# Weight tiles of a hybrid decoder layer staged in quarters instead of halves, with one more spare buffer for the weights that follow

**Trace summary.** The page is one execution under the profiler, slowest core; times in us unless marked ns, Lnnn a source line. Parts: engine busy times, 40 slices in busy tenths (PEclk is TensorE's granted clock), DMA queues, the critical chain, the costliest instruction groups (busy, mean ns, idle before and its releaser), DMA issues.

```text
span 1188.1 us, 23265 instructions; the slowest of 8 cores (1183.0 to 1188.1 us)
## 1 busy us (share of the span) xinstructions
PE 979.6 (82%) x10420; PEld 571.7 (48%) x10420; DVE 414.4 (35%) x806; ACT 280.6 (24%) x463; POOL 169.9 (14%) x81
## 2 busy tenths in 40 slices
PE   3689998999999999999999999866666666666764
PEld 1237776777787776777777653211111111111221
DVE  2408747557465757486773331000000000000001
ACT  2404524343425333343424321000000000000001
POOL 0004422222232232222322110000000000000000
PEclk9889999899999998999999899999999999999998
DMA  8992221112132211211115499999999999999994
GB/s 248 327 319 93 89 73 55 37 56 73 56 108 71 75 57 54 72 55 57 55 56 183 135 322 318 341 322 341 343 331 337 339 336 333 339 330 334 338 335 150
DMA packets 41346, 234.37 MB, mean 197 GB/s; under 512 B 6384, under 2 KB 6640, under 8 KB 18336
## 3 DMA queue, kind: packets, MB, share of 16 engines
q1 hardware_dynamic: 41248, 232.89, 59.3%
HBM read 232.34 MB, written 0.52 MB: 196 GB/s over the span
## 4 chain that ended last, share of the span: by engine, by line
PE 45%; DMA 42%; DVE 6%; ACT 4%; issue 1%; SPq 1%; POOL 0%; DVEq 0%; ACTq 0%; POOLq 0%
DMA c_raw<-w_ff 31%; PE bank L833 10%; PE bank L573 9%; PE bank L835 9%; PE bank L834 9%; DMA c_raw<-w_gate 6%; DMA f_raw<-w_first 4%; PE bank L923 2%; DMA w_raw<-w_tiles 2%; DVE rn L1252 1%; DVE rf L1373 1%; PE bank L770 1%; PE bank L769 1%; PE bank L619 1%; ACT w_hi L958 1%
## 5 line engine op out<-in xcount | busy, mean ns | idle before, releaser
L1510 POOL TENSOR_TENSOR w_lo<-w_raw,w_hi 128x1024 fp32r<-128x1024 f32 x68 | 164.3, 2417 | 512.7 <-ACT w_hi L958 512.7
L833 PE MATMUL bank<-x_all,w_hi 128*128 128x512 f32 x544 | 236.6, 435 | 1.0 <-POOL w_lo L1510 0.7
L923 PE MATMUL bank<-c_raw,act_op 128*64 128x512 f32 x640 | 157.8, 619 | 76.3 <-DMA c_raw<-w_ff 60.1
L835 PE MATMUL bank<-x_all,w_lo 128*128 128x512 f32 x544 | 214.9, 395 | 0.0
L834 PE MATMUL bank<-x_all,w_hi 128*128 128x512 f32 x544 | 214.4, 394 | 0.0
L923 PE MATMUL bank<-c_raw,hid 128*64 128x512 f32 x512 | 125.6, 608 | 75.2 <-DMA c_raw<-w_ff 74.9
L1454 DVE TENSOR_TENSOR h<-bank,h 128x512 f32<-128x512 f32 x4 | 2.8, 692 | 402.8 <-PE bank L923 402.6
L923 PEld LDWEIGHTS bank<-c_raw,act_op 128*64 128x64 f32 x640 | 43.6, 139 | 186.1 <-DMA c_raw<-w_ff 91.2
L833 PEld LDWEIGHTS bank<-x_all,w_hi 128*128 128x128 f32 x544 | 103.2, 190 | 44.4 <-issue 20.2
L923 PEld LDWEIGHTS bank<-c_raw,hid 128*64 128x64 f32 x512 | 36.9, 137 | 163.3 <-issue 162.7
L835 PEld LDWEIGHTS bank<-x_all,w_lo 128*128 128x128 f32 x544 | 103.1, 190 | 22.9
(11 more groups left out here) (262 smaller groups left out, 1182.9 us busy)
## 6 DMA issues: line engine op xcount, KB each, us to landing
c_raw<-w_ff SPq DMA_DIRECT2D x128, 1024.0 KB, 33.9
w_raw<-w_tiles SPq DMA_DIRECT2D x68, 512.0 KB, 3.9
f_raw<-w_first SPq DMA_DIRECT2D x16, 1104.0 KB, 24.2
c_raw<-w_out SPq DMA_DIRECT2D x16, 1024.0 KB, 10.5
c_raw<-w_gate SPq DMA_DIRECT2D x16, 1024.0 KB, 34.4
x_raw<-xT SPq DMA_DIRECT2D x8, 512.0 KB, 21.8
c_raw<-w_ple SPq DMA_DIRECT2D x2, 1024.0 KB, 15.8
cst<-consts SPq DMA_DIRECT2D x1, 1320.0 KB, 29.7
```

The costliest lines, as they stand in the source:

```text
L833: mm(acc[g % 2][:, :], wh, x_all[:, kt, 0, :], start=kt == 0, stop=False)
L835: last = mm(acc[g % 2][:, :], wl, x_all[:, kt, 0, :], start=False, stop=kt == KT - 1)
L923: last = mm(bank[pair + j][ph, :], a, c_raw[q % RING][:, f], start=q in starts, stop=q in ends, skip_group_check=True)
L1510: G.tensor_tensor(w_lo[:, n % 2, :, :], w_raw[:, n % 3, :, :], w_hi[:, n % 2, :, :].bitcast(F32), ALU.subtract).then_inc(sg("w_split"), 1)
```

**Timings so far.**

| | value |
|---|---|
| time, median of 3 runs | 1191.93 us (1188.25 to 1192.18) |
| profiled execution: its own time | 1189.91 us |
| profiled execution: span of the slowest core | 1188.1 us |
| spans of the 8 cores | 1183.0 to 1188.1 us |
| TensorE busy | 979.6 us (82%) |
| VectorE, ScalarE, GpSimd busy | 414.4, 280.6, 169.9 us |
| DMA | 234.37 MB, mean 197 GB/s |
| chain that ended last | PE 45%, DMA 42%, DVE 6%, ACT 4% |

**Task.**

```python
D_MODEL, SEQ, DEPTH, D_RWKV, D_FF, D_PLE = 2048, 512, 1, 1024, 8192, 256

u = rmsnorm(h, norm_mix[i])
z = u @ w_in[i]                        # the projection whose weight tiles the diff restages
z_rw, z_fox = z[..., :N_SHIFT], z[..., N_SHIFT:]
z_prev = jnp.pad(z_rw, ((0, 0), (1, 0), (0, 0)))[:, :-1]
z_rw = z_rw + (z_prev - z_rw) * mu_shift[i]
y_rw = rwkv7_mixer(z_rw, ...)          # a recurrence over all tokens, 16 heads of 64
fq, fk, fv, ff = jnp.split(z_fox, FOX_SPLITS, axis=-1)
y_fox = fox_mixer(fq, fk, fv, ff + b_f[i], q_norm[i], k_norm[i])   # attention with forgetting
h = h + jnp.concatenate([y_rw, y_fox], axis=-1) @ w_out[i]
u = rmsnorm(h, norm_mlp[i])
h = h + jnp.square(jax.nn.relu(u @ w_ff1[i])) @ w_ff2[i]
gate = jax.nn.sigmoid(rmsnorm(h, norm_ple[i]) @ w_ple_gate[i])
h = h + gate * (p[i] @ w_ple_proj[i])
return rmsnorm(h, norm_final)
```

**Change tried.** Quarters for halves, and the room given to a third spare buffer.

A unit is now 4 row blocks of a tile instead of 8 (136 units instead of 68). There are four raw buffers and three split ones, each of half the size, and the room that this leaves holds a third spare chunk; the weight tiles' space then holds two chunks, so the ring keeps 19. The last two tiles alternate by quarters. The issue points of the early chunks, and the points at which the queue waits for the features, are renumbered in quarters.

```diff
--- before.py
+++ after.py
@@ -56,12 +56,14 @@
     for _kind in ("fk", "fv"):
         TILES[TILES.index(None)] = (_kind, _i)
 NT = len(TILES)
-UK = KT // 2
+UK = KT // 4
+RAW, SPLIT = 4, 3
 HOOKS = KT
 
 
-UNITS = [(g, a) for g in range(NT - 2) for a in range(2)] + [(g, a) for a in range(2) for g in (NT - 2, NT - 1)]
-TILE_DONE = {g: UNITS.index((g, 1)) + 1 for g in range(NT)}
+UNITS = [(g, a) for g in range(NT - 2) for a in range(KT // UK)] + [(g, a) for a in range(KT // UK) for g in (NT - 2, NT - 1)]
+NU = len(UNITS)
+TILE_DONE = {g: UNITS.index((g, KT // UK - 1)) + 1 for g in range(NT)}
 
 
 
@@ -269,11 +271,11 @@
 
     x_raw = sb("x_raw", [P, KT, 2, T], [x_at])[:, :, 1, :]
     w_at = top[0]
-    w_raw = sb("w_raw", [P, 3, UK, P], top)
-    w_hi = sb("w_hi", [P, 2, UK, P], top, F32R)
-    w_lo = sb("w_lo", [P, 2, UK, P], top, F32R)
+    w_raw = sb("w_raw", [P, RAW, UK, P], top)
+    w_hi = sb("w_hi", [P, SPLIT, UK, P], top, F32R)
+    w_lo = sb("w_lo", [P, SPLIT, UK, P], top, F32R)
     spare_at = top[0]
-    SPARE = 2
+    SPARE = 3
     top[0] += SPARE * D * 4
     work = top[0]
 
@@ -361,9 +363,9 @@
     assert alg + 3 * D * 4 <= end_alg
     X_SLOTS = range(len(slots), len(slots) + KT // 2)
     slots += [x_at + n * D * 4 for n in range(KT // 2)]
-    W_SLOTS = range(len(slots), len(slots) + 3)
-    slots += [w_at + n * D * 4 for n in range(3)]
-    assert w_at + 3 * D * 4 <= spare_at
+    W_SLOTS = range(len(slots), len(slots) + 2)
+    slots += [w_at + n * D * 4 for n in range(2)]
+    assert w_at + 2 * D * 4 <= spare_at
     RING = len(slots)
     c_raw = [sb(f"c_raw{n}", [P, D], [a]) for n, a in enumerate(slots)]
 
@@ -498,24 +500,24 @@
                 sp.dma_start(c_raw[q % RING][:, :], chunks[q][3]).then_inc(sg(landed(q)[0]), 16)
 
 
-            for n in range(2 * NT):
-                if n - 2 > 0:
-                    sp.wait_ge(sg("w_split"), n - 2)
+            for n in range(NU):
+                if n - RAW + 1 > 0:
+                    sp.wait_ge(sg("w_split"), n - RAW + 1)
                 tile, a = UNITS[n]
-                sp.dma_start(w_raw[:, n % 3, :, :], w_tiles[tile, :, a * UK:(a + 1) * UK, :]).then_inc(sg(f"w_landed{n % 3}"), 16)
+                sp.dma_start(w_raw[:, n % RAW, :, :], w_tiles[tile, :, a * UK:(a + 1) * UK, :]).then_inc(sg(f"w_landed{n % RAW}"), 16)
                 if n == 2:
                     for dst, src in ((amask[:, :], amask_in), (lora_w[:, :], wa_in)):
                         sp.dma_start(dst, src).then_inc(sg("side_landed"), 16)
                     sp.wait_ge(sg("token_sums_done"), 1)
                     sp.dma_start(valid[:, :], valid_in).then_inc(sg("valid_landed"), 16)
-                if n in (NT, NT + 4):
-                    chunk((n - NT) // 4)
-                if n == 2 * NT - 4:
+                if n in (NU // 2, NU // 2 + 8, NU // 2 + 16):
+                    chunk((n - NU // 2) // 8)
+                if n == NU - 7:
                     sp.wait_ge(sg("features_ready"), NPAIR)
                     sp.wait_ge(sg("rhs_done"), 2 * NPAIR)
                     for q in FEATURE_SLOTS:
                         chunk(q)
-                if n == 2 * NT - 5:
+                if n == NU - 9:
 
                     sp.wait_ge(sg("rhs_done"), 2 * NPAIR)
                     for dst, src in ((g2a[:, :], g2[0, 0:P, :]), (g2b[:, :], g2[0, P:GATE, :])):
@@ -527,7 +529,7 @@
             for q in X_SLOTS:
                 sp.wait_ge(sg("x_spent"), past("x_spent") + q - X_SLOTS[0] + 1)
                 chunk(q)
-            sp.wait_ge(sg("unit_done"), 2 * NT)
+            sp.wait_ge(sg("unit_done"), NU)
             for q in W_SLOTS:
                 chunk(q)
             sp.wait_ge(sg("side_done"), 2)
@@ -829,7 +831,7 @@
                     pe.wait_ge(sg("mean_square_ready"), 1)
                 for k in range(UK):
                     kt = a * UK + k
-                    wh, wl = w_hi[:, u % 2, k, :], w_lo[:, u % 2, k, :]
+                    wh, wl = w_hi[:, u % SPLIT, k, :], w_lo[:, u % SPLIT, k, :]
                     mm(acc[g % 2][:, :], wh, x_all[:, kt, 0, :], start=kt == 0, stop=False)
                     mm(acc[g % 2][:, :], wh, x_all[:, kt, 1, :], start=False, stop=False)
                     last = mm(acc[g % 2][:, :], wl, x_all[:, kt, 0, :], start=False, stop=kt == KT - 1)
@@ -952,10 +954,10 @@
                 A(sqx[:, j % 2, :], x_raw[:, j, :], ACT.Square)
                 A(x_all[:, j, 0, :], x_raw[:, j, :], ACT.Copy, scale=pc("norm_mix", j)).then_inc(sg("x_hi"), 1)
             def weights_hi(u):
-                act.wait_ge(sg(f"w_landed{u % 3}"), past(f"w_landed{u % 3}") + 16 * (u // 3 + 1))
-                if u - 1 > 0:
-                    act.wait_ge(sg("unit_done"), u - 1)
-                A(w_hi[:, u % 2, :, :], w_raw[:, u % 3, :, :], ACT.Copy).then_inc(sg("w_hi_ready"), 1)
+                act.wait_ge(sg(f"w_landed{u % RAW}"), 16 * (u // RAW + 1))
+                if u - SPLIT + 1 > 0:
+                    act.wait_ge(sg("unit_done"), u - SPLIT + 1)
+                A(w_hi[:, u % SPLIT, :, :], w_raw[:, u % RAW, :, :], ACT.Copy).then_inc(sg("w_hi_ready"), 1)
 
             weights_hi(0)
             weights_hi(1)
@@ -1084,8 +1086,8 @@
                     act.wait_ge(sg("gate_done"), past("gate_done") + 1)
                     act.wait_ge(sg("bonus_parts"), past("bonus_parts") + 1)
                     A(gate[:, :, :], m8(bank[0][:, :]), ACT.Copy).then_inc(sg("gate_taken"), 1)
-                if n % (HOOKS // 2) == 1 and 2 <= n // (HOOKS // 2) + 1 < 2 * NT:
-                    weights_hi(n // (HOOKS // 2) + 1)
+                if n % UK == 1 and n // UK + 2 < NU:
+                    weights_hi(n // UK + 2)
                 pre(n)
                 for i in range(NPAIR):
                     features(i, n - FEATURES[i])
@@ -1496,18 +1498,18 @@
             G = nc.gpsimd
 
             G.memset(qbd[:, :, :], 0.0).then_inc(sg("cleared"), 1)
-            for n in range(2 * NT):
-                if n - 1 > 0:
-                    pool.wait_ge(sg("unit_done"), n - 1)
+            for n in range(NU):
+                if n - SPLIT + 1 > 0:
+                    pool.wait_ge(sg("unit_done"), n - SPLIT + 1)
                 if n == 1:
                     pool.wait_ge(sg("sumsq_spread"), 1)
-                if n == 2 * NT - 8:
+                if n == NU - 16:
                     pool.wait_ge(sg("features_ready"), NPAIR)
                     G.tensor_tensor(rk[:, :, :], r_own[:, :, :], per_pair("r_k"), ALU.mult).then_inc(sg("bonus_begun"), 1)
                     pool.wait_ge(sg("bonus_begun"), 1)
                     G.tensor_tensor(rk[:, :, :], rk[:, :, :], km_own[:, :, :], ALU.mult).then_inc(sg("bonus_parts"), 1)
                 pool.wait_ge(sg("w_hi_ready"), n + 1)
-                G.tensor_tensor(w_lo[:, n % 2, :, :], w_raw[:, n % 3, :, :], w_hi[:, n % 2, :, :].bitcast(F32), ALU.subtract).then_inc(sg("w_split"), 1)
+                G.tensor_tensor(w_lo[:, n % SPLIT, :, :], w_raw[:, n % RAW, :, :], w_hi[:, n % SPLIT, :, :].bitcast(F32), ALU.subtract).then_inc(sg("w_split"), 1)
                 if n == 1:
 
                     pool.wait_ge(sg("token_sums_done"), 1)
```

**Effect.** Slower: a run takes 0.97% more time than it did.

The kernel after takes 1202.12 us (median of 4 runs, 1201.82 to 1203.34), against 1192.06 us before (median of 4 runs): a ratio of 1.0097, 95% interval 1.0072 to 1.0122. One of the runs before took 1224.70 us in a slower state of the chip, in which some cores have a lower granted clock, and such runs are left out of all ratios here. The kernel is slower by 10 us between the medians and by 11.6 us by the ratio, where some 3 us were forecast; the forecast range ended at 1201 us.

A forecast was written before the change was run, and what follows sets the result against it. TensorE was taken to bound the weight tiles, the DMA weight stream the end; -4.0 + 6.4 + 0.8 = +3.2 us, about 1 us returned, 1 to 2 us of stall, total about +3: 1195.0 us, range 1188 to 1201.

The forecast's parts named there:

- The end is set by the stream of weights: From about 704 us the later stages' weights stream at 0.97 of the DMA engines, and that sets the end.
- The algebra chunks fall behind the last weight quarter and into the stream: End of the weight tiles: three chunks leave near 676.5 us, not 654.66, out of DMA idle time; 6.4 us net of one.
- the count of bytes: In the weight stream: three chunks more, one fewer at about 3.2 us each, a quarter tile more: +6.4 and +0.8 us.
- The stream starts 4 us sooner: At the stream's start, 680.56 us before: x's space comes free in smaller steps, the first about 4 us sooner; -4.0 us.
- the sum: Stream's start, chunks and quarter tile together: -4.0 + 6.4 + 0.8 = +3.2 us.
- About 1 us returns, since the queue ran almost dry before the wait that ends at 715.68: In the load queue near 715.68 us: it ran almost dry before a wait there, so about 1 us comes back.
- More and smaller splits are off the path, but for a stall of 1 to 2 us at the start: Weight tiles: TensorE stalls 1 to 2 us for the fourth quarter, first split saves 0.5; otherwise nearly all 500 us TensorE.
- The rival with the late copies: Weight tiles: ScalarE's late copies starve TensorE at several quarter boundaries, with the three chunks about 1201 us; slower had 0.25.

**Why the prediction was wrong.**

The main cause of the measured 0.97%: SyncE issues all loads in one order, and two things ahead of the last 143 of the 162 chunks became 8 to 10 us later at once. One is the transfer of the first 19 chunks, since the three chunks that go into the space of the recurrence's algebra slid behind the last weight quarter and out of idle DMA time; on the slowest cores the stream first ran out at 718 us before and at 726 after (0.69 of the DMA engines busy from 718 to 719, 0.41 from 726 to 727). The other is the wait for the last attention pair, behind which the own tokens' load and all chunks from number 19 on are queued; it ended at 725.1 instead of 714.8 us in the mean of the cores. Each hides the other. With the three algebra chunks put back alone the kernel stayed at a ratio of 1.0104 to the kernel before; with five chunks let past that wait alone, at 1.0094; with both, at 1.0015. By the traces TensorE lies behind much of both: it was 5.8 us late at step 507 of 544, where the prediction took its times from the kernel before.

**"The end is set by the stream of weights."** Right: all of the DMA engines are busy from 770 to 1150 us in both kernels, at 336 and 335 GB/s.

**"The algebra chunks fall behind the last weight quarter and into the stream."** Right, and the count of bytes (three chunks more, one fewer, a quarter tile more, +7.2 us) stands; at 336 GB/s it is 7.0 us, since the 328 GB/s taken for it are the mean of a window that reaches past the end of the stream. But as the whole cost it was not enough: moved back alone, they bought nothing.

**"The stream starts 4 us sooner."** Wrong, and the largest miss of the sum: it started at 682.14 us instead of 680.56, 1.6 us later. The start of the 518th step, taken from the kernel before as 675.04 us, came at 679.20, and from there the copy, the subtraction and the issue took 2.9 us and not 1.5. This term alone moves the sum from +3.2 to +8.8 us.

**"About 1 us returns, since the queue ran almost dry before the wait that ends at 715.68."** This step had the second limit wrong: it kept 715.68 us for a wait that the change moves. The wait ended at 725.47 on the slowest core. The stream was just running out then, and nothing came back: the dip cost 1.05 us before (0.85 and 0.94 of the DMA engines from 715 to 720 and from 720 to 725 us) and 1.45 after (0.76 and 0.95 from 725 to 730 and from 730 to 735). With the terms as measured the sum is an estimate of 1.6 + 7.0 + 0.4 = 9.0 us, of the 10 to 11.6 that were measured; the rest is not assigned. The wait is a limit of its own all the same: with the bytes taken out of the stream it alone kept the time where it was. It opened 10.7 us later, counted from the last matmul behind the first projection, and 9.8 of these can be told:

- The order of the last two tiles, 4 us. The attention of a pair starts when the tile with its keys is complete. With alternating quarters that is step 540, with alternating halves it was 536, because one more quarter of the other tile lies before it. TensorE's first matmul of that block started at 694.62 us before and 701.83 after: 2.7 of the 7.2 us are the four steps, and in the other 4.5 TensorE was late already. With the old order put back, the wait ended 4.0 us sooner and the time fell by 0.32%; TensorE's wait for `kh`, the normalised keys, was 0.43 us again and not 2.06, and the slow clock behind it (last section) was gone.
- TensorE itself, 5.8 us late at step 507 of 544 already (571.0 against 565.2 us from the last matmul behind the first projection, means of 8 cores). With the old order and the old place of the algebra chunks, so that of the change only the quarters and the spare chunk were left, it was 5.7 us late there, and the kernel 0.72% slower.

TensorE's first matmul of the last pair's attention, before and after:

```profile
694.62 1.02 PE L765 MATMUL bank<-kh,cst 128*128 128x512 f32 x2
...
701.83 1.10 PE L767 MATMUL bank<-kh,cst 128*128 128x512 f32 x2 [0.48 <-PE bank L837]
```

**"More and smaller splits are off the path, but for a stall of 1 to 2 us at the start."** The stall was right. Timeline of the kernel after, where TensorE waits for the fourth quarter:

```profile
97.40 0.39 PE L835 MATMUL bank<-x_all,w_hi 128*128 128x512 f32 x1
100.08 0.50 PE L835 MATMUL bank<-x_all,w_hi 128*128 128x512 f32 x1 [1.83 <-POOL w_lo L1512]
```

The rest was wrong. TensorE was idle 13.4 us between 90 and 650 us in the mean of the cores (11.0 before), and the time lost to the lower clock in that stretch (each 10 us window's length times one minus its granted clock) was 12.6 us (8.8 before). On the slowest cores the waits for the subtraction grew from 0.7 to 2.2 us, those for VectorE's key vector `kh` from 8.5 to 10.1 us, and others shrank. Nothing is lost at first: TensorE reaches the wait for `kh` near 392 us after 302.2 us before and 302.4 after, counted from the same matmul, because an earlier such wait, at 205 us, fell from 5.17 to 3.65 us and made up for the stall. The loss comes at that wait and the next one. TensorE at 392 us, before and after:

```profile
392.99 1.13 PE L769 MATMUL bank<-kh,qbd 128*128 128x512 f32 x2 [1.44 <-DVE kh L1376]
...
391.73 1.29 PE L771 MATMUL bank<-kh,qbd 128*128 128x512 f32 x2 [1.96 <-DVE kh L1378]
```

The wait is longer because a quarter's copy of 0.62 us now stands in ScalarE's order ahead of the square root that the chain needs. ScalarE's instructions of the kernel after, in order of time:

```profile
381.37 0.62 ACT L960 ACTIVATE w_hi<-w_raw 128x512 fp32r<-128x512 f32 x1
382.00 1.28 ACT L1059 ACT_TABLE_LOAD   x1
383.29 0.63 ACT L1059 ACTIVATE rf<-rf 128x512 f32<-128x512 f32 x1
```

Before, the clock stayed at 1.00 (2.4 GHz) over this wait; after, the windows from 390 to 402 us show 0.71 and 0.72, a mix of 2.4 and 1.2 GHz, which costs TensorE 3.4 us. Before and after (us, busy times, clock, DMA share, GB/s):

```profile
390.00:396.00 6.00, 4.56 (x14) 2.30 (x15) 6.00 (x10) 1.21 (x4) 0.00 (x0) 1.00 0.30 90
396.00:402.00 6.00, 6.00 (x91) 4.56 (x91) 5.82 (x14) 3.16 (x4) 2.40 (x1) 1.00 0.18 51
...
390.00:396.00 6.00, 4.27 (x7) 1.66 (x8) 5.75 (x11) 1.72 (x5) 1.37 (x1) 0.71 0.44 124
396.00:402.00 6.00, 6.00 (x81) 4.66 (x80) 5.01 (x12) 2.73 (x4) 1.27 (x1) 0.72 0.28 90
```

The second place is near 460 us. Two VectorE instructions before, then GpSimd and the same two after, in order of time:

```profile
456.83 0.68 DVE L1267 TENSOR_TENSOR rn<-zv 128x512 f32<-128x512 f32 x1
457.44 0.68 DVE L1272 TENSOR_TENSOR x<-dif,inv 128x512 f32<-128x512 f32 x1
...
459.04 3.08 POOL L1512 TENSOR_TENSOR w_lo<-w_raw,w_hi 128x512 fp32r<-128x512 f32 x2 [4.90 <-ACT w_hi L960]
...
459.19 1.78 DVE L1269 TENSOR_TENSOR rn<-zv 128x512 f32<-128x512 f32 x1
460.89 1.77 DVE L1274 TENSOR_TENSOR x<-dif,inv 128x512 f32<-128x512 f32 x1
```

The two instructions stand ahead of `kh` in VectorE's order, and two of GpSimd's subtractions now lie over them. The Trainium skill, "SBUF — State Buffer", section "SBUF: two separate sides", says that a VectorE operation with two SBUF inputs and a GpSimd operation that reads SBUF take turns on a shared port pair, each for its whole instruction. By that rule, the trace agrees: each of the two took 1.1 us longer, a little less than one subtraction of 1.27 us. TensorE's wait for `kh` grew from 1.9 to 4.1 us there. How the 5.8 us divide between copies in the way, subtractions in the way, and the clock after a wait is read from the traces and was not tried by a run.

The rival with the late copies, "ScalarE's late copies starve TensorE at several quarter boundaries", gave nearly the right time, 1201 us, by luck, since its mechanism was wrong: in the whole run the tile matmuls waited 2.2 us for GpSimd's subtraction, 1.8 of them in the stall at the start.

**What to carry to other kernels.**

When a queue issues loads in program order, list the waits in it, and for each the engine and the step that ends it; a change that moves any of them moves all that stands behind, even loads with their own buffers free. When two limits end within a few microseconds of each other, as the transfer of the first 19 chunks and the wait for the last attention pair did, undoing one shows nothing: undo both before either is called harmless. And where a step's number is computed from when a tile is complete, recompute it after a reordering: here four steps came in through a line that the diff doesn't touch.

**What the runs showed of the hardware.**

After a wait of TensorE the clock may stay or fall, and the cost of the fall can be larger than the wait. It stayed at 1.00 after a wait of 1.44 us at 392 us in the kernel before, and fell after one of 1.96 us at the same place in the kernel after. Near the end the kernel after waited 2.06 us for `kh`, and the matmuls behind it ran at the low level. TensorE in order of time:

```profile
702.85 3.65 PE L925 MATMUL bank<-c_raw,fox_out 128*64 128x512 f32 x16
708.57 1.12 PE L771 MATMUL bank<-kh,qbd 128*128 128x512 f32 x2 [2.06 <-DVE kh L1378]
709.62 1.73 PE L772 MATMUL bank<-c,cst 16*128 16x512 f32 x2
711.28 6.39 PE L925 MATMUL bank<-c_raw,fox_out 128*64 128x512 f32 x16
```

A window inside this stretch (us, busy times, clock, DMA share, GB/s):

```profile
710.00:715.00 5.00, 5.00 (x12) 1.24 (x12) 1.75 (x4) 1.54 (x3) 0.00 (x0) 0.50 1.01 338
```

The granted clock was 0.50 (1.2 GHz), and the last 16 matmuls took 6.39 us, against 3.65 us for the same 16 before, where the wait had been 0.44 us:

```profile
704.23 3.65 PE L923 MATMUL bank<-c_raw,fox_out 128*64 128x512 f32 x16
```

GpSimd's subtraction takes 1.34 us for a quarter and 2.42 us for a half, ScalarE's copy 0.63 and 1.06 us: a quarter costs more than half of a half, but that sum (30 us for both engines over the run: ScalarE's copies 84.5 against 71.7 us, GpSimd's subtractions 181.7 against 164.3) falls into idle time of both and is not as such what the time went to; by the traces, single copies and subtractions cost where they stand ahead of the chain to `kh` or lie over it.
